# State-space loop with GpSimd summing the rotated products, outputs two chunks behind, and six homes for the chunk tables

## The chip, the cores and the metric

The kernel runs on one core of one Trainium2 chip. The metric is the device time of one execution in microseconds (us). The kernel before was timed three times: median 2097.96 us, from 2096.14 to 2098.98.

## The reference, cut to what matters

Two layers on x of 1 x 256 x 2048 (float32). Layer 0 is a gated linear recurrence beside sliding-window attention; layer 1, in which the change lies, is a grouped state-space model (S5) and a gated (GLU) projection. Each is followed by an MLP with a squared ReLU and a hidden width of 8192. The part that the change touches:

```python
bu = einsum('blgh,gph->blgp', u, b_bar)          # 128 groups of 16 channels, 64 complex states
_, h = lax.associative_scan(_linear_combine, (lam_bar, bu), axis=1)
y = real(einsum('blgp,ghp->blgh', h, c)) + d_skip * u
g = gelu(y) @ w_glu                              # 2048 x 4096
val, gate = split(g, 2)
x = x + val * sigmoid(gate)
```

## The kernel before, in words

All matrix products with the large weights take a weight block of 512 KB from HBM (`raw`), split it in a high part on ScalarE (`Wh`, line 1026) and a low part on VectorE (`Wl`, line 1388), and multiply with TensorE (lines 624 and 626 in the MLPs, 963 and 965 in the first GLU pieces). Such a split of unit (g, s) on ScalarE waits until TensorE has done the unit that used the same `Wh` buffer (`unit_done`).

**The state-space loop** stands between layer 0's MLP and the GLU projection. The 2048 channels go in 16 chunks, c = 0 to 15, of 8 groups each. Time steps are taken four at a time, so that the scan runs over 64 positions, and the complex decay is taken out by a rotation before the scan and put back after it. One chunk goes through these steps:

1. GpSimd scales the input, `s5_input` (line 2132), into `us2`, a ring of four.
2. TensorE, `s5_in` (line 915): 16 float32 products, which the trace shows as 32 matmuls, into the one bank `v_bank`.
3. VectorE, `s5_rotate` (1829, 1830): two multiplications with the chunk's cosines and sines into `ab`.
4. GpSimd, `s5_turned` (2139): their difference, `zb`.
5. VectorE, `s5_scan`: the scan (1838), with decays that ScalarE has written (`s5_decay`, 1303), then two multiplications (1843, 1844) back into `pp`, a ring of two.
6. TensorE, `s5_out` (928, 933): 8 direct products and 32 with `pp`, 80 matmuls in the trace, into the one bank `y_bank`. Of the 32 products, pairs share the same weights: the cosine and the sine product of one state part.
7. ScalarE, `s5_gelu` (1312), into `yb`, a ring of two.
8. SyncE stores `yb` to HBM (line 539), waits until it has landed, and loads it in another layout as `yt` (546), a ring of three. Before it loads `yt` of chunk c it waits for the low half of chunk c - 3 (`a2_ready`).
9. ScalarE, `s5_high` (1317): the high half of the GLU's operand in `A2`. GpSimd, `s5_low` (2144): its low half.

A chunk's tables (weights of steps 2 and 6, cosines and sines: `S_ALL` columns, 1 MB) are in one of five `slot` homes. SyncE reloads them in the same loop, line 515: after the store of chunk c it issues the load for chunk c + 5.

TensorE's order is in(0), in(1), and then for c = 1 to 15: in(c + 1), out(c - 1), and from c = 8 on `glu_piece(c - 8)`; then piece 8, out(15), and pieces 9 to 15. A piece is 8 matmuls of the GLU's first two column blocks. Pieces 0 to 3 need chunks 0 to 3 of `A2`, pieces 4 to 7 chunks 4 to 7, 8 to 11 chunks 8 to 11, and 12 to 15 chunks 12 to 15. Pieces 2u and 2u + 1 are one weight unit.

ScalarE's order in iteration c is decay(c + 1), gelu(c), high(c - 3), and after c = 9, 11 and 13 the high split of GLU unit 4, 5 or 6, which takes the `Wh` buffer of unit 0, 1 or 2. VectorE's order has the low splits of the same units:

```python
for c in range(KC):
    if c in (11, 13, 15):
        split(P_GLU + 1, (c - 11) // 2)
    if c + 1 < KC:
        s5_rotate(c + 1)
    s5_scan(c)
```

GpSimd's order is turned(c), input(c + 2), low(c - 4), and the last four low halves after the loop.

Of the kernel before, what the change touches and what calls it, by code (L numbers as in the profile page):

```python
# [29 lines left out]
ALU = mybir.AluOpType  # L30
AX = mybir.AxisListType

P = 128
D = 2048
L = 256
KC = D // P
# [5 lines left out]
HD = 64  # L42
# [7 lines left out]
NU = KC // UK  # L50
# [3 lines left out]
SH = 16  # L54
CT = 4
NC4 = L // CT
NSLOT = 5
S_IN, S_OUT, S_DIR, S_COS, S_SIN, S_ALL = 0, 512, 1024, 1280, 1536, 2048
TWO_PI_INV = 1.0 / (2.0 * math.pi)
MAGIC = 1.5 * 2.0 ** 23  # L60
# [69 lines left out]
def trunk_kernel(nc, x, mix_norm_e, w_in_e, conv_w, conv_b, lru_wa, lru_ba, lru_wx, lru_bx, lru_lambda,  # L130
# [4 lines left out]
    with ctx:  # L135
        def sb(name, shape, dt=F32, on=ctx):
            return on.enter_context(nc.sbuf_tensor(name, shape, dt))

        def sem(name):
            return ctx.enter_context(nc.semaphore(name))  # L140
# [6 lines left out]

        xT = sb("xT", [P, KC, L])
        with ExitStack() as o:
            slot = sb("slot", [P, NSLOT - 1, S_ALL], on=o)  # L150
        A1 = sb("A1", [P, KC, 2 * L], F32R)
        with ExitStack() as o:
            xc = sb("xc", [P, LC, L], on=o)
# [45 lines left out]
        kd = sb("kd", [P, NKV, L])  # L199
        vw = sb("vw", [P, 3, P])  # L200
        rsel = sb("rsel", [NH, NH, HD])
        cross = sb("cross", [P, 2, 2, L])
        sq = sb("sq", [P, 2, L])
        ss = sb("ss", [P, 2, L])
# [122 lines left out]
        s5_rho = sem("s5_rho")  # L327
        s5_g = sem("s5_g")
        s5_p = sem("s5_p")
        s5_y = sem("s5_y")  # L330
        s5_ge = sem("s5_ge")
        s5_hi = sem("s5_hi")
# [31 lines left out]
        def y_bank():  # L364

            return px[:, 2, 0:L].rearrange("p (t n) -> p t n", t=TPC)
# [13 lines left out]

        def slot_of(c):

            return slot[:, c % NSLOT, :] if c % NSLOT < NSLOT - 1 else slot_last[:, :]

        def cos_of(c):

# [57 lines left out]
        def _(sp):  # L444
# [72 lines left out]
            sp.wait_ge(kd_stored, 16)  # L517
            for j in range(2, 8):
                load_pair(g + 8 + j, w_down[0], (QTR - 1) * D, j * TW)
                if j - 2 < NSLOT:  # L520
                    load_slot(j - 2)
            def load_glu(u):

# [10 lines left out]

            for u in range(2 * NU):
                load_glu(u)
            for c in range(KC):
                sp.wait_ge(s5_ge, c + 1)
                sp.dma_start(y_d[c].rearrange("(t q) (j n) -> (q j) t n", t=TPC, j=CT), yb[:, c % 2])\
                    .then_inc(y_stored[c % 2], 16)  # L540
                if c + NSLOT < KC:
                    load_slot(c + NSLOT)
                sp.wait_ge(y_stored[c % 2], 16 * (c // 2 + 1))
                if c >= 3:
                    sp.wait_ge(a2_ready, 48 + c - 2)
                sp.dma_start(yt[:, c % 3, :], y_d[c]).then_inc(y_loaded[c % 3], 16)
                if c in (12, 14):
                    load_third((c - 12) // 2)
# [17 lines left out]
        def _(pe):  # L566
# [351 lines left out]

            def s5_out(c):

                pe.wait_ge(s5_p, c + 1)
                if c >= 1:
                    pe.wait_ge(s5_ge, c)
                direct = slot_of(c)[:, S_DIR:S_COS].rearrange("p (t n) -> p t n", t=TPC)
                for t in range(TPC):
                    for g in range(2):
                        own = slice(64 * g, 64 * g + 64)
                        mm(y_bank()[own, t, :], direct[own, t], us2[own, c % 4, t, :], start=True, stop=False)
                    for k, w, m in ((0, 0, 0), (0, 1, 1), (1, 1, 0), (1, 0, 1)):
                        for g in range(2):  # L930
                            own = slice(64 * g, 64 * g + 64)
                            n = S_OUT + (2 * t + k) * HD
                            last = mm(y_bank()[own, t, :], slot_of(c)[own, n:n + HD], pp[own, c % 2, w, t, m, 0:NC4],  # L933
                                      start=False, stop=((k, m) == (1, 1)))
                last.then_inc(s5_y, 1)

            def position_sum(squares, first, last):
# [40 lines left out]
            for c in range(1, KC):  # L978
                if c + 1 < KC:
                    s5_in(c + 1)  # L980
                s5_out(c - 1)
                if c >= 8:
                    glu_piece(c - 8)
            glu_piece(8)
            s5_out(KC - 1)
            for n in range(9, 4 * NU):
                glu_piece(n)

            phase(P_GLU + 2, 14, A2)
# [19 lines left out]
        def _(act):  # L1009
# [311 lines left out]
            root.inc(fn(rss[:, :], nv[:, 0:NC4], ACT.Sqrt))  # L1321
            act.preload_act_table(ACT.Gelu_apprx_tanh)
            s5_decay(0)
            for c in range(KC):
                if c + 1 < KC:
                    s5_decay(c + 1)
                s5_gelu(c)
                if c >= 3:
                    s5_high(c - 3)
                if c in (9, 11, 13):  # L1330
                    split(P_GLU + 1, (c - 9) // 2)
# [552 lines left out]
        def _(pool):  # L1884
# [249 lines left out]
            def s5_turned(c):  # L2134
# [3 lines left out]
                    pool.wait_ge(s5_g, c - 1)  # L2138
                tt(zb[:, c % 2], ab[:, c % 2, 0], ab[:, c % 2, 1, :, ::-1, :], ALU.subtract).then_inc(s5_z, 1)

            def s5_low(c):

                pool.wait_ge(s5_hi, c + 1)
                tt(A2[:, c, L:2 * L], yt[:, c % 3, :], A2[:, c, 0:L].bitcast(F32), ALU.subtract).then_inc(a2_ready, 1)
# [3 lines left out]
                s5_input(c)  # L2148
            for c in range(KC):
                s5_turned(c)  # L2150
                if c + 2 < KC:
                    s5_input(c + 2)
                if c >= 4:
                    s5_low(c - 4)
            for c in range(KC - 4, KC):
                s5_low(c)

            norm_squares(4, 0)
# [28 lines left out]
```

## Time and profile before

| | |
|---|---|
| median of 3 runs | 2097.96 us |
| the profiled execution | 2091.72 us |
| its span (first to last instruction) | 2089.9 us |
| mean TensorE clock granted in it | 0.991 |
| TensorE busy | 2037.5 us, 97% of the span |
| VectorE, ScalarE, GpSimd busy | 64%, 45%, 36% |
| first `s5_in` of the loop starts | 1098.5 us |
| GLU piece 12, the first that needs chunk 15, starts | 1188.1 us |

The profiled execution took 6.2 us less than the median of the timed runs. "Busy" counts compute instructions; matmuls are pipelined, so that TensorE's busy share is high wherever it has something queued. The granted clock is a fraction of 2.4 GHz: 1.00 is 2.4 GHz and 0.50 is 1.2 GHz. In the timeline a row gives the start, the duration, the engine and line, the tiles, and in brackets how long the engine was idle before, and what ended that.

### The profile page before, as it was taken

To read this page: it belongs to the slowest core of one execution; us is meant where nothing else is said; L and a number is where in the kernel's file an instruction comes from. 1 tells how busy PE (TensorE), PEld (TensorE's weight loads), DVE (VectorE), ACT (ScalarE), POOL (GpSimd) and SP (SyncE) were. 2 spreads that over 40 slices of the span, in tenths; PEclk is the share of its full clock that TensorE was granted. 3 is DMA by queue.
4 is the path that set the end of the run, shared out by engine and by line. 5 is a ranking of instruction groups with operands and counts; after the bars stand their busy time and mean duration, and the time that the engine had idled before them with its cause. 6 is when DMAs were issued, how large, how long until landed. Compare 5 with 4: busy or idle time off the path is not lost.

```text
span 2089.9 us, 37989 instructions
## 1 busy us (share of the span) xinstructions
PE 2037.5 (97%) x13983; PEld 1760.5 (84%) x13983; DVE 1340.3 (64%) x1507; ACT 940.4 (45%) x1244; POOL 743.4 (36%) x1094
## 2 busy tenths in 40 slices
PE   8989989999999999999998999999999999999998
PEld 7778878888888888888887888888888888888887
DVE  6876778655765566567667666676566556655653
ACT  6346644444443444434552344444444444444443
POOL 2053147898988898880235310000000000000000
PEclk9989999999999999999998999999999999999999
DMA  7534585666676666677886556656656666556564
GB/s 214 171 97 128 152 218 174 201 193 204 188 224 193 201 187 215 202 228 233 263 275 217 182 170 200 186 172 194 184 180 192 189 183 188 183 188 182 181 191 131
DMA packets 374604, 400.03 MB, mean 191 GB/s; under 512 B 23152, under 2 KB 367488, under 8 KB 370400
## 3 DMA queue, kind: packets, MB, share of 16 engines
q1 hardware_dynamic: 366912, 371.77, 57.9%
q0 software_dynamic: 5216, 24.52, 3.8%
q10 hardware_dynamic: 2368, 2.24, 0.3%
q8 instruction: 75, 1.23, 0.3%
q14 instruction: 33, 0.27, 0.0%
HBM read 371.87 MB, written 25.17 MB: 190 GB/s over the span
## 4 chain that ended last, share of the span: by engine, by line
PE 76%; POOL 14%; DVE 4%; issue 3%; ACT 2%; DMA 1%; ACTq 0%; DVEq 0%; POOLq 0%
PE ps L624 46%; PE ps L626 23%; DVE Wl L1388 1%; POOL t L2052 1%; PE px L933 1%; POOL stg L2055 1%; POOL t L2053 1%; POOL t L2051 1%; POOL t L2054 1%; POOL stg L2056 1%; PE px L915 1%; ACT Wh L1026 1%; PE ps L963 1%; POOL stg L2058 1%; POOL stg L2072 1%
## 5 line engine op out<-in xcount | busy, mean ns | idle before, releaser
L624 PE MATMUL ps<-A,Wh 128*128 128x512 f32 x5024 | 1768.4, 400 | 6.9 <-DVE Wl L1388 6.2
L626 PE MATMUL ps<-A,Wl 128*128 128x256 f32 x5024 | 1361.2, 281 | 0.0
L1388 DVE TENSOR_TENSOR Wl<-raw,Wh 128x1024 fp32r<-128x1024 f32 x660 | 840.8, 1286 | 594.4 <-ACT Wh L1026 587.6
L624 PEld LDWEIGHTS ps<-A,Wh 128*128 128x128 f32 x5024 | 928.1, 188 | 214.7 <-issue 9.1
L1026 ACT ACTIVATE Wh<-raw 128x1024 fp32r<-128x1024 f32 x660 | 689.1, 1057 | 774.3 <-PE ps L626 497.2
L626 PEld LDWEIGHTS ps<-A,Wl 128*128 128x128 f32 x5024 | 950.7, 189 | 28.5
L1938 POOL TENSOR_TENSOR sq<-xT 128x512 f32 (+1 forms) x23 | 31.6, 1376 | 293.2 <-DVE xT L1861 154.3
L1222 ACT ACTIVATE A<-cross 128x512 f32 (+1 forms) x64 | 40.4, 632 | 203.7 <-DVE cross L1777 203.7
L1459 DVE TENSOR_TENSOR cross<-ps,cross 128x512 f32<-128x512 f32 x161 | 110.1, 684 | 16.3 <-ACT cross L1031 16.1
L1031 ACT ACTIVATE cross<-ps 128x512 f32<-128x512 f32 x163 | 94.7, 581 | 14.7 <-PE ps L624 10.1
L1780 DVE TENSOR_TENSOR A<-cross,A 128x512 f32 (+1 forms) x64 | 47.6, 743 | 57.4 <-ACT A L1222 57.4
L1469 DVE TENSOR_TENSOR xT<-xT,cross 128x512 f32 (+1 forms) x72 | 54.3, 754 | 7.7 <-DVE cross L1459 6.6
L1777 DVE SCALAR_TENSOR_TENSOR cross<-cross 128x512 f32<-128x512 f32 x64 | 47.0, 734 | 2.2
L1775 DVE TENSOR_TENSOR cross<-cross,rs 128x512 f32<-128x512 f32 x64 | 46.7, 729 | 2.2
L2055 POOL TENSOR_TENSOR stg<-t 128x4 f32<-128x4 f32 (+2 forms) x96 | 44.7, 466 | 7.5
L2053 POOL TENSOR_TENSOR t<-stg 128x4 f32<-128x4 f32 (+2 forms) x96 | 43.9, 458 | 7.5
L2054 POOL TENSOR_TENSOR t<-stg 128x4 f32<-128x4 f32 (+2 forms) x96 | 42.7, 445 | 7.5
L2052 POOL TENSOR_TENSOR t<-stg 128x4 f32<-128x4 f32 (+2 forms) x96 | 41.7, 435 | 7.5
L2056 POOL TENSOR_TENSOR stg<-t 128x4 f32<-128x4 f32 (+2 forms) x96 | 43.5, 453 | 0.0
L1476 DVE SCALAR_TENSOR_TENSOR A<-xT,pcol,A (+1 forms) x32 | 29.7, 970 | 17.4 <-ACT A L1346 11.1
L2051 POOL TENSOR_TENSOR t<-stg 128x4 f32<-128x4 f32 (+2 forms) x96 | 38.1, 397 | 7.6
L1952 POOL TENSOR_TENSOR xc<-xb,pcol 128x512 f32<-128x512 f32 x4 | 7.7, 1936 | 85.2 <-DVE xb L1686 85.2
(341 smaller groups left out, 1414.0 us busy)
## 6 DMA issues: line engine op xcount, KB each, us to landing
raw<-in_w_up_dram SPq DMA_DIRECT2D x256, 512.0 KB, 4.0
raw<-in_w_down_dram SPq DMA_DIRECT2D x256, 512.0 KB, 3.8
raw<-in_w_glu_dram SPq DMA_DIRECT2D x64, 512.0 KB, 4.6
raw<-in_w_in_e_dram SPq DMA_DIRECT2D x52, 512.0 KB, 3.9
raw<-in_w_out_e_dram SPq DMA_DIRECT2D x32, 512.0 KB, 4.1
s_params<-stg POOLq DMA_DIRECT2D x16, 1024.0 KB, 6.1
slot<-s_params SPq DMA_DIRECT2D x13, 1024.0 KB, 7.2
slot_last<-s_params SPq DMA_DIRECT2D x3, 1024.0 KB, 8.2
```

What stands on the lines that cost most here:

```text
L624: wide = lambda: mm(ps[:, b + t, :], Wh[:, s, c, cols], A[:, k, :], start=(n == 0), stop=(n == KC - 1))
L626: half = lambda: mm(ps[:, b + t, 0:L], Wl[:, s, c, cols], A[:, k, 0:L], start=False, stop=False)
L1026: fn(Wh[:, s], raw[:, s], ACT.Copy).then_inc(hi_split, 1)
L1031: fn(cross[:, d], banks[:, :, L:2 * L], ACT.Copy).then_inc(crossed, 1)
L1388: tt(Wl[:, s], raw[:, s], Wh[:, s].bitcast(F32), ALU.subtract).then_inc(lo_split, 1)
L1459: tt(cross[:, d] if dest is None else dest, banks[:, :, 0:L], cross[:, d], ALU.add).then_inc(pair_read, 1)
L2051: link(tt(tmp[0][:, :, 0:n], c0, ct_, ALU.mult))
L2052: link(tt(tmp[1][:, :, 0:n], s0, st_, ALU.mult))
L2053: link(tt(tmp[2][:, :, 0:n], s0, ct_, ALU.mult))
L2054: link(tt(tmp[3][:, :, 0:n], c0, st_, ALU.mult))
L2055: tt(cos[:, :, n:2 * n], tmp[0][:, :, 0:n], tmp[1][:, :, 0:n], ALU.subtract)
L2056: link(tt(sin[:, :, 0, n:2 * n], tmp[2][:, :, 0:n], tmp[3][:, :, 0:n], ALU.add))
```

## The change

- GpSimd adds, in place, the cosine and the sine product of `pp` (`s5_unturned`, one 128 x 512 addition per chunk), in iteration c for chunk c - 1, between turned(c) and input(c + 2). TensorE's `s5_out` waits for this sum (`s5_sum`) and has 16 products with `pp` in place of 32.
- TensorE: out(c - 2) in place of out(c - 1) in iteration c, and pieces from c = 10 on in place of 8; after the loop out(14), piece 6, out(15), and pieces 7 to 15.
- ScalarE: the decays are written one iteration earlier, ahead of gelu(c) as decay(c + 2).
- GpSimd: low(c - 6) in place of low(c - 4); after the loop the sum of chunk 15 and six low halves.
- Six homes for the tables: the sixth lies over `cross`, `sq` and `ss` and is loaded after the norm's root is ready (`rss_ready`); in the loop the load for chunk c + 6 follows the store of chunk c.

VectorE's program, the places of the three splits on ScalarE and VectorE, and SyncE's wait for the low half of chunk c - 3 are unchanged.

```diff
-NSLOT = 5
+NSLOT = 6
...
-                if j - 2 < NSLOT:
+                if j - 2 < NSLOT - 1:
                     load_slot(j - 2)
...
             for u in range(2 * NU):
                 load_glu(u)
+            sp.wait_ge(rss_ready, 1)
+            load_slot(NSLOT - 1)
             for c in range(KC):
                 sp.wait_ge(s5_ge, c + 1)
...
             def s5_out(c):
 
-                pe.wait_ge(s5_p, c + 1)
+                pe.wait_ge(s5_sum, c + 1)
...
-                    for k, w, m in ((0, 0, 0), (0, 1, 1), (1, 1, 0), (1, 0, 1)):
+                    for k in range(2):
                         for g in range(2):
                             own = slice(64 * g, 64 * g + 64)
                             n = S_OUT + (2 * t + k) * HD
-                            last = mm(y_bank()[own, t, :], slot_of(c)[own, n:n + HD], pp[own, c % 2, w, t, m, 0:NC4],
-                                      start=False, stop=((k, m) == (1, 1)))
+                            last = mm(y_bank()[own, t, :], slot_of(c)[own, n:n + HD], pp[own, c % 2, 0, t, k, 0:NC4],
+                                      start=False, stop=(k == 1))
...
             for c in range(1, KC):
                 if c + 1 < KC:
                     s5_in(c + 1)
-                s5_out(c - 1)
-                if c >= 8:
-                    glu_piece(c - 8)
-            glu_piece(8)
+                if c >= 2:
+                    s5_out(c - 2)
+                if c >= 10:
+                    glu_piece(c - 10)
+            s5_out(KC - 2)
+            glu_piece(6)
             s5_out(KC - 1)
-            for n in range(9, 4 * NU):
+            for n in range(7, 4 * NU):
                 glu_piece(n)
...
             s5_decay(0)
+            s5_decay(1)
             for c in range(KC):
-                if c + 1 < KC:
-                    s5_decay(c + 1)
+                if c + 2 < KC:
+                    s5_decay(c + 2)
                 s5_gelu(c)
...
+            def s5_unturned(c):
+
+                pool.wait_ge(s5_p, c + 1)
+                both = pp[:, c % 2, :, :, :, 1:NC4 + 1]
+                tt(both[:, 0], both[:, 0], both[:, 1, :, ::-1, :], ALU.add).then_inc(s5_sum, 1)
...
             for c in range(KC):
                 s5_turned(c)
+                if c >= 1:
+                    s5_unturned(c - 1)
                 if c + 2 < KC:
                     s5_input(c + 2)
-                if c >= 4:
-                    s5_low(c - 4)
-            for c in range(KC - 4, KC):
+                if c >= 6:
+                    s5_low(c - 6)
+            s5_unturned(KC - 1)
+            for c in range(KC - 6, KC):
                 s5_low(c)
```

**TensorE, iteration 13, before:** in(14), out(12), and the start of piece 5.

```order
L915 MATMUL px<-us,slot_last 64x64 x16
L928 MATMUL px<-us,slot 64x64 x2
L933 MATMUL px<-pp,slot 64x64 x8
L928 MATMUL px<-us,slot 64x64 x2
L933 MATMUL px<-pp,slot 64x64 x8
L928 MATMUL px<-us,slot 64x64 x2
L933 MATMUL px<-pp,slot 64x64 x8
L928 MATMUL px<-us,slot 64x64 x2
L933 MATMUL px<-pp,slot 64x64 x8
L963 MATMUL ps<-A,Wh 128x512
```

The same iteration in the changed kernel, whose lines 921, 934, 939 and 969 are 915, 928, 933 and 963 of before: in(14), out(11), and the start of piece 3.

```order
L921 MATMUL px<-us,slot 64x64 x16
L934 MATMUL px<-us,slot_over_sums 64x64 x2
L939 MATMUL px<-pp,slot_over_sums 64x64 x4
L934 MATMUL px<-us,slot_over_sums 64x64 x2
L939 MATMUL px<-pp,slot_over_sums 64x64 x4
L934 MATMUL px<-us,slot_over_sums 64x64 x2
L939 MATMUL px<-pp,slot_over_sums 64x64 x4
L934 MATMUL px<-us,slot_over_sums 64x64 x2
L939 MATMUL px<-pp,slot_over_sums 64x64 x4
L969 MATMUL ps<-A,Wh 128x512
```

In the same place behind in(14) there is now the output of chunk 11 and not of chunk 12, with half the products of `pp`, and piece 3 and not piece 5.

**GpSimd, iterations 14 and 15 and what follows the loop, before:** turned (2139) and low halves (2144).

```order
L2139 TENSOR_TENSOR zb<-ab 128x512 [waits s5_g,s5_rot]
L2144 TENSOR_TENSOR A<-yt,A 128x256 [waits s5_hi]
L2139 TENSOR_TENSOR zb<-ab 128x512 [waits s5_g,s5_rot]
L2144 TENSOR_TENSOR A<-yt,A 128x256 [waits s5_hi] x5
```

The same place in the changed kernel: turned (2148), the sum (2154) and low halves (2159).

```order
L2148 TENSOR_TENSOR zb<-ab 128x512 [waits s5_g,s5_rot]
L2154 TENSOR_TENSOR pp<-pp 128x8x64 [waits s5_p]
L2159 TENSOR_TENSOR A<-yt,A 128x256 [waits s5_hi]
L2148 TENSOR_TENSOR zb<-ab 128x512 [waits s5_g,s5_rot]
L2154 TENSOR_TENSOR pp<-pp 128x8x64 [waits s5_p]
L2159 TENSOR_TENSOR A<-yt,A 128x256 [waits s5_hi]
L2154 TENSOR_TENSOR pp<-pp 128x8x64 [waits s5_p]
L2159 TENSOR_TENSOR A<-yt,A 128x256 [waits s5_hi] x6
```

The low halves of chunks 10 and 11 stood inside the loop, before the last turned or right behind it; now both stand behind the sum of chunk 15.

## Rows read from the trace of the kernel before

**Rows 1.** The profile's page, busy time by engine (share of span, instructions).

```profile
PE 2037.5 (97%) x13983; PEld 1760.5 (84%) x13983; DVE 1340.3 (64%) x1507; ACT 940.4 (45%) x1244; POOL 743.4 (36%) x1094
```

**Rows 2.** Busy time by window, 1130 to 1170: PE, PEld, DVE, ACT, POOL, clock, DMA.

```profile
1130.00:1140.00 10.00, 8.63 (x285) 8.39 (x281) 9.10 (x13) 2.34 (x6) 5.30 (x6) 1.00 0.94 291
...
1150.00:1160.00 10.00, 10.00 (x244) 9.07 (x241) 9.46 (x12) 3.40 (x7) 6.29 (x6) 1.00 0.91 311
...
```

**Rows 3.** Timeline of TensorE, one iteration: start us, us, engine, line, operation.

```profile
1151.84 1.15 PE L915 MATMUL px<-us,slot 64*64 64x64 f32 x32
1152.82 0.28 PE L928 MATMUL px<-us,slot 64*64 64x64 f32 x4
...
1155.25 0.50 PE L963 MATMUL ps<-A,Wh 128*128 128x512 f32 x1
...
1156.86 1.15 PE L915 MATMUL px<-us,slot 64*64 64x64 f32 x32
```

**Rows 4.** Timeline of VectorE, one iteration with a split.

```profile
1152.04 2.14 DVE L1388 TENSOR_TENSOR Wl<-raw,Wh 128x1024 fp32r<-128x1024 f32 x1 [0.26 <-ACT Wh L1026]
1154.10 0.68 DVE L1829 TENSOR_TENSOR ab<-px,slot 128x512 f32<-128x512 f32 x1
...
1155.30 1.22 DVE L1838 TENSOR_TENSOR_SCAN px<-px,zb 128x512 f32<-128x512 f32 x1
...
1157.16 0.68 DVE L1844 TENSOR_TENSOR pp<-px,slot 128x512 f32<-128x512 f32 x1
```

**Rows 5.** Timeline of GpSimd, the same iteration and the next.

```profile
1151.83 1.27 POOL L2139 TENSOR_TENSOR zb<-ab 128x512 f32<-128x512 f32 x1
1153.05 1.72 POOL L2132 TENSOR_TENSOR us<-us,rss 128x256 f32<-128x256 f32 x1
1156.13 0.74 POOL L2144 TENSOR_TENSOR A<-yt,A 128x256 fp32r<-128x256 f32 x1 [1.36 <-ACT A L1317]
...
1158.05 0.74 POOL L2132 TENSOR_TENSOR us<-us,rss 128x256 f32<-128x256 f32 x1
```

**Rows 6.** Timeline of ScalarE at the first split.

```profile
1150.37 0.39 ACT L1312 ACTIVATE yb<-px 128x256 f32<-128x256 f32 x1 [3.86 <-PE px L933]
...
1150.95 1.05 ACT L1026 ACTIVATE Wh<-raw 128x1024 fp32r<-128x1024 f32 x1
```

**Rows 7.** Timeline of SyncE's queue and TensorE: table reloads and the wait for one.

```profile
1115.47 0.51 SPq L515 DMA_DIRECT2D slot<-s_params  x1
...
1121.08 0.51 SPq L515 DMA_DIRECT2D slot<-s_params  x1
...
1128.30 1.15 PE L915 MATMUL px<-us,slot 64*64 64x64 f32 x32 [2.09 <-issue]
...
1143.59 0.51 SPq L515 DMA_DIRECT2D slot<-s_params  x1
```

**Rows 8.** Timeline of the loop's start: last product of chunk 0.

```profile
1107.13 0.68 DVE L1844 TENSOR_TENSOR pp<-px,slot 128x512 f32<-128x512 f32 x1
```

**Rows 9.** Timeline of the loop's end: products, stores, a load, projection.

```profile
1176.23 0.68 DVE L1844 TENSOR_TENSOR pp<-px,slot 128x512 f32<-128x512 f32 x1
1175.85 0.43 SPq L539 DMA_DIRECT2D s_y_d<-yb  x1
...
1178.10 0.33 SPq L546 DMA_DIRECT2D yt<-s_y_d  x1
...
1180.95 0.36 SPq L539 DMA_DIRECT2D s_y_d<-yb  x1
...
1188.13 0.53 PE L963 MATMUL ps<-A,Wh 128*128 128x512 f32 x1 [3.28 <-POOL A L2144]
```

**Rows 10.** Busy time and clock by window, a short wait and the loop's end.

```profile
1125.00:1129.00 4.00, 1.91 (x65) 1.80 (x62) 2.72 (x4) 1.17 (x3) 3.05 (x5) 1.00 0.99 299
...
1188.00:1190.00 2.00, 1.87 (x7) 1.64 (x8) 0.41 (x1) 1.99 (x3) 0.45 (x1) 0.60 0.78 269
1190.00:1192.00 2.00, 2.00 (x8) 1.71 (x8) 1.95 (x2) 0.51 (x1) 0.00 (x0) 0.54 0.05 9
```

More of the change, by code:

```diff
@@ L149, in trunk_kernel @@
         with ExitStack() as o:
-            slot = sb("slot", [P, NSLOT - 1, S_ALL], on=o)
+            slot = sb("slot", [P, 4, S_ALL], on=o)
         A1 = sb("A1", [P, KC, 2 * L], F32R)
@@ L201, in trunk_kernel @@
         rsel = sb("rsel", [NH, NH, HD])
+        with ExitStack() as o:
+            slot_over_sums = sb("slot_over_sums", [P, S_ALL], on=o)
         cross = sb("cross", [P, 2, 2, L])
@@ L329, in trunk_kernel @@
         s5_p = sem("s5_p")
+        s5_sum = sem("s5_sum")
         s5_y = sem("s5_y")
@@ L381, in slot_of @@
         def slot_of(c):
-            return slot[:, c % NSLOT, :] if c % NSLOT < NSLOT - 1 else slot_last[:, :]
+            n = c % NSLOT
+            return slot[:, n, :] if n < 4 else slot_last[:, :] if n == 4 else slot_over_sums[:, :]
         def cos_of(c):
```

## The prediction

> **What bounds the kernel now.** I began with the page. TensorE is busy for 97% of the span [rows 1], so a change counts only where TensorE waits or where its own work gets less. The change lies in the state-space loop, 90 of the 2090 us, and I read that stretch by windows, then as a timeline. The reader is to see three different limits in it.
>
> From 1130 to 1140 TensorE is not full (8.63 of 10 us), while the DMA engines are at a share of 0.94 and move 291 GB/s [rows 2]. What they move are the chunk tables. The reload for chunk 7 is issued at 1121.08 and in(7) starts at 1128.30, behind 2.09 us of idle that no engine ends: the table takes 7.2 us, and TensorE waits for it [rows 7]. The reloads for chunks 6 and 12 are issued at 1115.47 and 1143.59, which is 4.7 us per chunk; with y's store and load a chunk is 1.31 MB, and 1.31 MB at 291 GB/s is 4.5 us. So until about chunk 10 the reloads set the pace.
>
> From chunk 8 on there are GLU pieces too, and from 1150 to 1160 TensorE is full [rows 2]. An iteration is 5.02 us: 0.98 for in, 2.43 for out, 1.61 for the piece with its gaps [rows 3].
>
> VectorE needs about 3.7 us for a chunk: 1.2 for the rotation, and 1154.10 to 1157.84 for all of it [rows 4]. GpSimd's subtraction takes 1.27, its input 0.74 and its low half 0.74 [rows 5].
>
> The end is a latency: last product done at 1176.9, store(15) issued 1180.95, piece 12 starts at 1188.13 behind 3.28 us of idle [rows 9]. The start of piece 12 is the mark I use: what follows it is unchanged, so its shift is the kernel's.
>
> **The change, part by part.**
>
> *Fewer matmuls.* An out has 80 matmuls in 2.43 us, 30 ns each; 32 fall away: 0.97 us per chunk, 15.6 us over 16 chunks, if TensorE were the limit everywhere. An iteration with a piece becomes about 4.05 us (0.98, 1.46, 1.61). It is the limit from before in some 8 iterations only.
>
> *The sum on GpSimd.* It has the shape of the subtraction, so 1.27 us. It brings GpSimd to 1.27 + 1.27 + 0.74 + 0.74 = 4.0 us per chunk, below the reload's 4.5 to 4.7. It also stands before input(c + 2), which now can't end sooner than 2.1 us behind the last product of chunk c - 1; in takes 1 us then, and the rotation wants it 3.7 us behind that product. Cost zero in the steady part, hidden by VectorE's own work. Where VectorE and GpSimd hold each other up it would cost more: the split at 1152.04 takes 2.14 us, ending 1.1 us behind the subtraction that it overlaps, and the input takes 1.72 in place of 0.74 [rows 4, 5]. The rotation and scan rows keep their 0.68 and 1.22 us beside GpSimd's. By the Trainium skill (SBUF — State Buffer, "Who interferes with whom") the two engines lock a shared port pair for a whole instruction where VectorE has two SBUF inputs, and the later one stands still; by that rule each of the three splits could be held by up to one sum, together at most 3.8 us more. My schedule has GpSimd idle at two of the three, so I take nothing.
>
> *Start of the loop.* pp(0) is ready at 1107.8 as before [rows 8]. Its sum ends at 1109.1, input(3) at 1109.9, in(3) at 1111 to 1112, out(0) at 1114 to 1114.5. So the first reload of the loop, now that for chunk 6, goes out at about 1115.1, as before at 1115.47 [rows 7], though one fewer is needed: the sixth table is loaded while the DMA engines are idle.
>
> *The paced part.* Reload 12 goes out 6 steps later; by 4.55 us per step (between 4.5 and 4.7) that is 1142.4, and in(12) can start at 1149.6, against 1151.84 before. Then out(9), which now follows in(12), ends at about 1152.0. Before, out(9) ended at 1150.3, when its gelu starts [rows 6]. **Term 1: +1.7 us** for the same event, bounds -3.6 (VectorE's pace, rival B) and +3.7 (4.7 us steps and a landing 1 us later).
>
> *The splits.* This is what decides. VectorE's low split before rotate(12) needs ScalarE's high split, which stands behind gelu(9). Before, out(9) ran one iteration ahead of that and the wait was 0.26 us [rows 4]: gelu at 1150.37, high split at 1150.95, low split 1152.04. Now out(9) runs in TensorE's iteration 11, and in(13), next there, waits for rotate(12), which is behind the split. Besides, ScalarE's split overwrites `Wh` of unit 0, whose piece 1 now comes right behind out(9). So from the end of out(9): piece 1.5, ScalarE 1.1 and semaphores 0.15, VectorE's split 1.3 (2.14 - 0.85 for the overlap), rotate 1.2: in(13) starts 5.4 us behind out(9), of which TensorE idles 3.85. VectorE then goes through pp(11) 3.7 us behind rotate(12)'s start, sum(11) 1.35, input(14) 0.75, in(14) 0.95, out(11) 1.5: the next out(9)-like event comes 4.0 + 3.7 + 1.35 + 0.75 + 0.95 + 1.5 = 12.3 us later, for two chunks, against 10.0 before, twice 5.02 [rows 3]. From out(11) to in(15) it is 5.4 again, and then in, out(12), a piece and out(13), 1.0 + 1.45 + 1.5 + 1.45: out(13) ends 10.8 us behind out(11), its sum being in time. Behind out(13) come piece 5 and both splits once more, 4.05 us, then scan and products of chunk 15, 2.5: pp(15) is 6.6 us behind. In all, out(9) to pp(15) takes 12.3 + 10.8 + 6.6 = 29.7 us, before 1150.3 to 1176.9 = 26.6. **Term 2: +3.1 us**, bounds -1 (one wait less than I see) and +7 (each split also behind a sum).
>
> *The tail.* Before, 11.2 us lay between the end of pp(15) and piece 12 [rows 9]. Now the sum adds 1.35, then low(10), 0.75, for which SyncE's queue waits before it may load yt(13); behind that stand store(14), yt(14) 2.25 us behind it (as 1175.85 to 1178.10), a weight load, and store(15) 0.85 later; from store(15) to piece 12 are 7.2 us as before [rows 9]. With 0.4 to issue yt(13) this is 12.9 us. **Term 3: +1.7 us**, bounds -1 (store(15) bound by its gelu alone) and +4. Pieces 7 to 11 (five times 1.5) fill most of this, three pieces did before; they shorten nothing that piece 12 waits for.
>
> *The clock.* Before, 3.28 us of idle ahead of piece 12 were followed by windows at 0.60 and 0.54, so at the 1.2 GHz level; 2.09 us of idle ahead of in(7) left the clock at 1.00 [rows 7, 9, 10]. The new idle stretches of 3.85 us are on the far side of both, so I expect in(13), out(10) and in(15), out(12) at half speed: +1.2 us each where out is on the chain. In return TensorE has more pieces ahead of piece 12 and idles less there, which gives back some 1.9 us (4 us at half speed). **Term 4: +0.5 us**, bounds -2 and +3.
>
> Sum: 1.7 + 3.1 + 1.7 + 0.5 = +7.0 us. The profiled execution of 2091.72 would become 2098.7, and the median of 2097.96, which is what is predicted, 2105.
>
> **The rivals.**
>
> *A, TensorE's saving counts (faster).* If the high split waits for nothing that is late, the eight full iterations give back 0.97 us each, 7.8, and five pieces in place of three cover the 3.28 us of idle at the end: -11, 2087. It decides by one thing: whether low split 0 starts before TensorE is ready for in(13). For it speaks that TensorE was full there and VectorE waited for it; against it the order, in which in(13) can't pass out(9), piece 1, both splits and rotate(12). Chance 0.12.
>
> *B, the tables come sooner (no measurable change).* With six homes the reloads might keep to VectorE's 3.7 us or GpSimd's 4.0: pp(9) is then 9 x 3.7 + 0.8 us (the start's loss) behind pp(0), at 1141.9, in(12) 2.3 later, out(9) ends at 1146.7, term 1 is -3.6, and the sum +1.7: 2100. Against it: 291 GB/s at a share of 0.94 leaves no room for 1.31 MB in 4.0 us (328 GB/s). For it: one reload fewer. Chance 0.24.
>
> *C, the waits feed each other (much slower).* yt(c) waits for low(c - 3), now two iterations later on GpSimd, and the reload of c + 7 stands behind it in SyncE's queue. From reload to reload that is a circle over three chunks: 7.2 landing, 2.5 in and out, 1.6 input and low half behind the next out, 0.9 to issue: 12.2, or 4.07 us per chunk, below 4.55. Were landings at 9 us it would be 4.7 and the loop 3 to 5 us longer again: 2111. Chance 0.08.
>
> **How the numbers follow.** The forecast has 0.56: 2105, by its own bounds 2101 to 2110. About 0.2% (4.2 us) is what a measurement of this kernel can tell from no change. Faster by that: A, 0.12. The same: B, and the lower edge of the forecast, 0.26. Slower: the rest, 0.62. The range leaves out A and the far end of C: 2098 to 2110.
>
> **What would show it.** Right: in the changed trace the low splits follow ScalarE's split with waits of 2 us or more in place of 0.3; TensorE idles over 3 us ahead of in(13) and in(15); store(15) comes 5 us or more behind pp(15); the reloads still go out every 4.5 us. Wrong: iterations of 4.1 us from chunk 10 to 15, or reloads every 4.0. The prediction is wrong in its core if the idle ahead of in(13) is under 1 us.

## The result and the profile after

The changed kernel takes 2107.07 us (median of 7 runs, 2102.99 to 2109.69), the kernel before 2098.98 us beside it (median of 7, 2096.14 to 2101.49). The ratio is 1.0042, with a 95% interval of 1.0029 to 1.0054: slower by 0.4%. The profiled execution of the changed kernel took 2107.38 us, with a mean granted clock of 0.982 in place of 0.991.

The page of the changed kernel, its span and the busy line:

```profile
span 2105.6 us, 36981 instructions
...
PE 2035.3 (97%) x13471; PEld 1757.6 (83%) x13471; DVE 1336.2 (63%) x1507; ACT 941.6 (45%) x1244; POOL 758.4 (36%) x1110
```

TensorE has the 512 matmuls fewer that the change takes away, and GpSimd 16 instructions more, 15 us in all [rows 1]. TensorE's busy time fell by 2.2 us only, and not by the 15.6 that the missing matmuls would take at full clock: part of the loop ran at half clock, as the windows below show. The span grew by 15.7.

What lies ahead of the loop is the same code in both kernels, but its length differs from one execution to the next: the norm's root is ready between 1097 and 1106 us in the profiled executions of this case. So I measure the loop from the multiplication that ends the root to the last wide matmul of piece 15. Everything behind that matmul took 894.4 to 894.8 us in every one of these executions. First the kernel before, then the changed one:

```profile
1097.41 0.23 DVE L1432 TENSOR_TENSOR rss<-rss,nw 128x64 f32<-128x64 f32 x1
...
1195.13 0.40 PE L963 MATMUL ps<-A,Wh 128*128 128x512 f32 x1
```

```profile
1102.81 0.23 DVE L1441 TENSOR_TENSOR rss<-rss,nw 128x64 f32<-128x64 f32 x1
...
1211.16 0.40 PE L969 MATMUL ps<-A,Wh 128*128 128x512 f32 x1
```

From start to start that is 97.7 us before (97.72) and 108.4 after (108.35): the loop is **10.6 us** longer, and the other 5 us of the spans' difference lie ahead of it. Below, "root to last piece" means this stretch. It too comes from one profiled execution of each kernel and varies by some microseconds, as the experiments show; the timed ratio is the measure of what a change costs. To compare a moment with one of before, 5.40 us (1102.81 - 1097.41) are taken off.

The second and third split of VectorE in the kernel before (the first is in [rows 4]):

```profile
1162.16 2.16 DVE L1388 TENSOR_TENSOR Wl<-raw,Wh 128x1024 fp32r<-128x1024 f32 x1 [0.35 <-ACT Wh L1026]
...
1172.29 2.15 DVE L1388 TENSOR_TENSOR Wl<-raw,Wh 128x1024 fp32r<-128x1024 f32 x1 [0.37 <-ACT Wh L1026]
```

VectorE's timeline in the changed kernel, the three splits and the last product:

```profile
1162.19 1.23 DVE L1397 TENSOR_TENSOR Wl<-raw,Wh 128x1024 fp32r<-128x1024 f32 x1 [5.42 <-ACT Wh L1034]
...
1175.70 1.23 DVE L1397 TENSOR_TENSOR Wl<-raw,Wh 128x1024 fp32r<-128x1024 f32 x1 [4.97 <-ACT Wh L1034]
...
1188.32 1.22 DVE L1397 TENSOR_TENSOR Wl<-raw,Wh 128x1024 fp32r<-128x1024 f32 x1 [4.07 <-ACT Wh L1034]
...
1191.33 0.68 DVE L1853 TENSOR_TENSOR pp<-px,slot 128x512 f32<-128x512 f32 x1
```

These are the rows that decide. Where VectorE waited 0.26 [rows 4], 0.35 and 0.37 us for ScalarE's high split, it now waits 5.42, 4.97 and 4.07 us, and behind the first two waits stand a rotation and a scan, behind the third the scan of chunk 15. ScalarE shows why:

```profile
1159.46 0.39 ACT L1320 ACTIVATE yb<-px 128x256 f32<-128x256 f32 x1 [2.92 <-PE px L939]
...
1161.10 1.06 ACT L1034 ACTIVATE Wh<-raw 128x1024 fp32r<-128x1024 f32 x1 [0.95 <-PE ps L971]
...
1196.19 0.38 ACT L1320 ACTIVATE yb<-px 128x256 f32<-128x256 f32 x1 [6.78 <-PE px L939]
```

The gelu of chunk 9 comes first in ScalarE's order and starts at once when out(9) is done. The high split behind it then waits 0.95 us more, for the last narrow matmul of piece 1 (line 971), since that piece reads the `Wh` buffer that the split overwrites. (The last row is the gelu of chunk 15.) TensorE's rows are the other side of it:

```profile
1141.22 1.94 PE L921 MATMUL px<-us,slot 64*64 64x64 f32 x32 [2.41 <-DMA slot<-s_params]
...
1156.87 1.15 PE L921 MATMUL px<-us,slot 64*64 64x64 f32 x32
...
1164.76 1.65 PE L921 MATMUL px<-us,slot 64*64 64x64 f32 x32 [3.76 <-DVE ab L1839]
...
1178.27 1.54 PE L921 MATMUL px<-us,slot 64*64 64x64 f32 x32 [3.75 <-DVE ab L1839]
...
1193.32 0.48 PE L934 MATMUL px<-us,slot 64*64 64x64 f32 x4 [3.05 <-POOL pp L2154]
...
1205.70 0.47 PE L969 MATMUL ps<-A,Wh 128*128 128x512 f32 x1 [0.85 <-POOL A L2159]
```

TensorE is idle for 3.76 us ahead of in(13) and 3.75 ahead of in(15), for the rotation that stands behind the split, and for 3.05 ahead of out(15). In return it waits only 0.85 us ahead of piece 12, where it waited 3.28 [rows 9].

Busy time by window (PE, PEld, DVE, ACT, POOL, clock, DMA) shows what such waits do to the clock:

```profile
1120.00:1124.00 4.00, 3.38 (x64) 3.38 (x66) 2.52 (x5) 0.66 (x2) 2.94 (x3) 0.50 0.66 182
1140.00:1143.00 3.00, 1.78 (x34) 1.81 (x36) 1.54 (x3) 0.59 (x1) 3.00 (x3) 0.72 1.04 371
1160.00:1165.00 5.00, 1.24 (x14) 0.88 (x14) 2.81 (x4) 1.21 (x2) 1.26 (x3) 1.00 0.97 340
1165.00:1169.00 4.00, 4.00 (x80) 3.93 (x77) 3.96 (x6) 0.70 (x2) 2.20 (x3) 0.57 0.40 166
1206.00:1210.00 4.00, 4.00 (x25) 3.49 (x24) 2.84 (x3) 3.30 (x5) 0.02 (x1) 1.00 0.46 139
```

After the idle stretch that ends at 1164.76 the clock is at 0.57, near the 1.2 GHz level, for the 80 matmuls that follow; behind piece 12 it is at 1.00, where it was at 0.60 and 0.54 before [rows 10].

SyncE's queue, the reloads of chunks 6 and 12, then the last stores of `yb` and loads of `yt`:

```profile
1120.61 0.50 SPq L519 DMA_DIRECT2D slot<-s_params  x1
...
1147.73 0.50 SPq L519 DMA_DIRECT2D slot<-s_params  x1
...
1194.02 0.33 SPq L552 DMA_DIRECT2D yt<-s_y_d  x1
...
1194.40 0.43 SPq L545 DMA_DIRECT2D s_y_d<-yb  x1
...
1197.60 0.33 SPq L552 DMA_DIRECT2D yt<-s_y_d  x1
...
1198.46 0.51 SPq L545 DMA_DIRECT2D s_y_d<-yb  x1
```

And GpSimd at the end, the sum of chunk 15 and the low halves of chunks 10 and 11:

```profile
1192.08 1.18 POOL L2154 TENSOR_TENSOR pp<-pp 128x512 f32<-128x512 f32 x1 [5.87 <-DVE pp L1853]
1193.22 1.41 POOL L2159 TENSOR_TENSOR A<-yt,A 128x256 fp32r<-128x256 f32 x2
```

The reloads still go out every 4.52 us (27.12 us for six). The tail reads as a queue: sum(15), the low halves, then yt(13) at 1194.02 and store(14), and store(15) only at 1198.46, 2.3 us behind the start of its gelu at 1196.19.

### The profile page after: what moved, and what is told of

It is laid out like the page before. It is cut to its first block, busy times and chain, and to the rows that moved or that the text cites. A ratio compares the mean times of both kernels' runs of the same rounds, so it can differ in the third digit from the quotient of the medians.

```text
span 2105.6 us, 36981 instructions
## 1 busy us (share of the span) xinstructions
PE 2035.3 (97%) x13471; PEld 1757.6 (83%) x13471; DVE 1336.2 (63%) x1507; ACT 941.6 (45%) x1244; POOL 758.4 (36%) x1110
## 4 chain that ended last, share of the span: by engine, by line
PE 72%; POOL 14%; DVE 5%; issue 3%; DMA 3%; ACT 2%; SPq 0%; ACTq 0%; DVEq 0%; POOLq 0%
PE ps L630 44%; PE ps L632 22%; DVE Wl L1397 2%; POOL t L2063 1%; POOL t L2062 1%; ACT Wh L1034 1%; POOL stg L2064 1%; POOL t L2060 1%; DMA s_y_d<-yb 1%; POOL stg L2065 1%; POOL t L2061 1%; PE px L921 1%; DMA raw<-in_w_up_dram 1%; PE ps L969 1%; POOL t L2078 1%
## 5 line engine op out<-in xcount | busy, mean ns | idle before, releaser
L2063 POOL TENSOR_TENSOR t<-stg 128x4 f32<-128x4 f32 (+2 forms) x96 | 50.1, 522 | 7.5
L2062 POOL TENSOR_TENSOR t<-stg 128x4 f32<-128x4 f32 (+2 forms) x96 | 44.2, 461 | 7.5
L2060 POOL TENSOR_TENSOR t<-stg 128x4 f32<-128x4 f32 (+2 forms) x96 | 39.2, 408 | 7.6
L921 PE MATMUL px<-us,slot 64*64 64x64 f32 x384 | 18.8, 267 | 21.3 <-DVE ab L1839 10.5
```

The costliest lines, as they stand in the source:

```text
L2060: link(tt(tmp[0][:, :, 0:n], c0, ct_, ALU.mult))
L2062: link(tt(tmp[2][:, :, 0:n], s0, ct_, ALU.mult))
L2063: link(tt(tmp[3][:, :, 0:n], c0, st_, ALU.mult))
```

## The experiments

My theory: the time goes into the three splits, whose ScalarE half now stands behind an output two chunks late and a piece two iterations late. Rivals: the sum itself costs it (a longer chain, or the port that it shares with VectorE), the tail behind sum(15) costs it, or the tables and their six homes do.

### Splits one iteration later, and VectorE's third behind the loop

```diff
-                if c in (11, 13, 15):
-                    split(P_GLU + 1, (c - 11) // 2)
+                if c in (12, 14):
+                    split(P_GLU + 1, (c - 12) // 2)
...
                 s5_scan(c)
+            split(P_GLU + 1, 2)
```

> The changed kernel, with VectorE's low splits of GLU units 4, 5 and 6 moved: ahead of rotate(13) and rotate(15) and behind the loop, in place of ahead of rotate(12), rotate(14) and scan(15). Theory S (the splits stall the loop, since the high splits wait for an out and a piece that now come one or two iterations later): VectorE's idle time ahead of its splits in the loop falls from 14.5 us in all to under 3, TensorE's idle stretches of 3.75 us ahead of in(13) and in(15) go, and the time falls by 8 to 13 us, to 2094 to 2099. Rival G (GpSimd's sum and the reloads set the pace and the splits only sit where the time is lost): under 3 us, 2104 or more.

Measured: 2097.24 us (2095.61 for the kernel before, timed beside it), ratio 1.0004 [0.9992, 1.0017], root to last piece 96.2 us. In its trace, VectorE's splits, the gelu and the store of chunk 15, and TensorE's piece 12:

```profile
1157.97 2.20 DVE L1397 TENSOR_TENSOR Wl<-raw,Wh 128x1024 fp32r<-128x1024 f32 x1 [0.39 <-ACT Wh L1034]
...
1167.41 1.40 DVE L1397 TENSOR_TENSOR Wl<-raw,Wh 128x1024 fp32r<-128x1024 f32 x1
...
1175.07 1.22 DVE L1397 TENSOR_TENSOR Wl<-raw,Wh 128x1024 fp32r<-128x1024 f32 x1
...
1179.33 0.39 ACT L1320 ACTIVATE yb<-px 128x256 f32<-128x256 f32 x1 [3.18 <-DMA s_y_d<-yb]
...
1182.85 0.51 SPq L545 DMA_DIRECT2D s_y_d<-yb  x1
...
1190.38 0.77 PE L969 MATMUL ps<-A,Wh 128*128 128x512 f32 x1 [4.24 <-POOL A L2160]
```

Waits of 5.42, 4.97 and 4.07 us became one of 0.39, and the loss is gone from the time. This is one move in VectorE's order; the sum, the lag and the homes are all still there. So the splits hold the loss.

The trace also shows what limits this kernel in their place. From gelu(9) to the end of pp(15) it takes 19.9 us, where the kernel before took 26.5 and the changed kernel 32.5: the loop is now 6.6 us shorter than before the change. But from there to piece 12 it takes 15.2 us in place of 11.2, and TensorE waits 4.24 us ahead of it. SyncE's queue stores `yb` of a chunk, waits until it has landed and loads `yt`, one chunk after the other: gelu(15) waits 3.18 us for an earlier store, since `yb` is a ring of two, and its own store is issued only 3.5 us behind its start. Most of what the shorter loop gains is lost there.

### The same move in the kernel before, as a control

> The kernel before with VectorE's three splits one iteration later (ahead of rotate(13), rotate(15), behind the loop), a control: by theory S the move is worth 8 us in the changed kernel since the outs are late there, and here, where VectorE waits 0.3 us for ScalarE, it gives 0 to 3 us (the last split off the chain). If the move pays by itself, whatever the outs do: 6 us or more.

```profile
1165.59 1.26 DVE L1388 TENSOR_TENSOR Wl<-raw,Wh 128x1024 fp32r<-128x1024 f32 x1
...
1175.61 1.26 DVE L1388 TENSOR_TENSOR Wl<-raw,Wh 128x1024 fp32r<-128x1024 f32 x1
...
1184.54 1.42 DVE L1388 TENSOR_TENSOR Wl<-raw,Wh 128x1024 fp32r<-128x1024 f32 x1
```

The splits lost their short wait and most of their long form (1.26, 1.26 and 1.42 us in place of 2.14 to 2.16), and the ratio is 1.0000 [0.9986, 1.0014], with root to last piece at 99.4 us. Later splits are worth nothing that shows by themselves; in the changed kernel they are worth what the change took.

### The lag without the sum

The changed kernel with 32 products of `pp` per output again, and no sum; outputs, pieces and low halves keep their new places.

```diff
-                pe.wait_ge(s5_sum, c + 1)
+                pe.wait_ge(s5_p, c + 1)
...
-                    for k in range(2):
+                    for k, w, m in ((0, 0, 0), (0, 1, 1), (1, 1, 0), (1, 0, 1)):
...
-                if c >= 1:
-                    s5_unturned(c - 1)
...
-            s5_unturned(KC - 1)
```

> The changed kernel without the sum on GpSimd: outputs two chunks behind, with all 32 products of pp as in the kernel before, which wait for the products and not for a sum. Theory S: the place of the outs costs, not the sum; an out is 0.97 us longer, but a sum of 1.2 us falls out of the chain from split to split, so the time is that of the changed kernel within 2 us, 2105 to 2109. Rival M (TensorE's fewer matmuls count for something that hides a larger loss): slower by up to 15 us, 2110 to 2122. Rival G (the sum on GpSimd is the cost): near the kernel before, 2097 to 2101.

```profile
1165.14 1.23 DVE L1397 TENSOR_TENSOR Wl<-raw,Wh 128x1024 fp32r<-128x1024 f32 x1 [6.32 <-ACT Wh L1034]
...
1181.54 1.23 DVE L1397 TENSOR_TENSOR Wl<-raw,Wh 128x1024 fp32r<-128x1024 f32 x1 [6.41 <-ACT Wh L1034]
...
1195.76 1.23 DVE L1397 TENSOR_TENSOR Wl<-raw,Wh 128x1024 fp32r<-128x1024 f32 x1 [5.48 <-ACT Wh L1034]
```

Ratio 1.0056 [1.0039, 1.0072], root to last piece 110.3 us. The loss is there without any sum, with the same three waits, each 0.9 to 1.4 us longer, which fits an output with 32 matmuls more, 0.97 us at full clock. Beside the lag, the sum is not what costs.

### The later splits without the sum

> The changed kernel with the splits one iteration later and without the sum (outs two behind, all 32 products). By theory S the shorter outs are worth something once the splits don't stall: an iteration with a piece is 5.0 us in place of 4.1, tables at 4.6, so 3 to 6 us above the kernel with the splits one iteration later. If reloads alone set the pace: no difference within 2 us.

This is the first experiment with the edit of the last one. Ratio 1.0007 [0.9995, 1.0019]; root to last piece 99.2 us; waits at the splits 1.32, 1.31 and 0.99 us. I had expected the missing saving to show in the time, and it did not: against 1.0004 [0.9992, 1.0017] with the sum, 512 matmuls fewer, 15.6 us of TensorE's work, have no effect that these intervals can show. Each of them is 2.5 us wide to either side, so a gain of some 3 us, as the two traces differ (96.2 and 99.2 us), is not excluded.

The traces say where the rest goes. With the sum gelu(15) starts 77.3 us behind the root, without it 85.7, and in the kernel before 83.1; so the shorter outputs do bring the loop forward. From gelu(15) to piece 12 it is the other way round, 11.0 us with the sum and 8.0 without (7.6 before): the chunks that come earlier wait for the stores and loads of `y` in SyncE's queue, as the rows of chunk 15 under the first experiment show. These are single executions; the two other kernels with the sum and with later splits (below) have gelu(15) at 78.7 and 81.1.

### The sum alone, in the kernel before

Outputs one chunk behind, low halves four behind, and the sum of chunk c - 1 between turned(c) and input(c + 2).

```diff
-                pe.wait_ge(s5_p, c + 1)
+                pe.wait_ge(s5_sum, c + 1)
...
-                    for k, w, m in ((0, 0, 0), (0, 1, 1), (1, 1, 0), (1, 0, 1)):
+                    for k in range(2):
...
                 s5_turned(c)
+                if c >= 1:
+                    s5_unturned(c - 1)
```

> The kernel before with the sum on GpSimd alone: out(c - 1) waits for the sum of chunk c - 1 and has 16 products of pp, all else (outputs one chunk behind, low halves four behind, five homes, pieces from c = 8) as before. By the theory that the sum and the shorter outs are sound and the place of the outs is what costs: no stall at the splits (VectorE waits 1 us or less there), 4.5 to 4.6 us per chunk in place of 5.02 in the iterations with pieces, a tail 0.3 us longer: 1 to 4 us below the kernel before. Rival G (the sum on GpSimd costs): 3 us or more above it.

Ratio 1.0078 [1.0065, 1.0091], root to last piece 112.3 us: the slowest of all, on the other side of what I expected. One turn of the loop, of GpSimd, TensorE and ScalarE:

```profile
1154.02 0.74 POOL L2151 TENSOR_TENSOR A<-yt,A 128x256 fp32r<-128x256 f32 x1 [3.01 <-ACT A L1318]
1154.72 1.27 POOL L2140 TENSOR_TENSOR zb<-ab 128x512 f32<-128x512 f32 x1
1155.95 1.18 POOL L2146 TENSOR_TENSOR pp<-pp 128x512 f32<-128x512 f32 x1
1157.18 0.33 PE L929 MATMUL px<-us,slot 64*64 64x64 f32 x4 [1.19 <-POOL pp L2146]
...
1158.85 0.39 ACT L1313 ACTIVATE yb<-px 128x256 f32<-128x256 f32 x1 [4.42 <-PE px L934]
...
1159.13 0.41 ACT L1318 ACTIVATE A<-yt 128x256 fp32r<-128x256 f32 x1
...
1159.61 0.73 POOL L2151 TENSOR_TENSOR A<-yt,A 128x256 fp32r<-128x256 f32 x1 [1.80 <-ACT A L1318]
```

GpSimd's low half of one chunk holds up turned and the sum (0.70 + 1.23 + 1.23 us), the output follows the sum (1.67), then the gelu and the high half of three chunks back (0.76), and that releases the next low half: 1154.02 to 1159.61, a closed circle of 5.6 us per chunk, above the 4.5 of the tables (the turns ahead of it, from out to out at 1143.60, 1150.38 and 1157.18, took 6.8). In the change the output is two chunks behind and the low half six, and its reloads keep to 4.5 us: the circle is open there. Which of the two opens it was not tried. The sum, then, can't be judged without them.

### The low halves of chunks 10 and 11 ahead of sum(15), alone and with the later splits

```diff
+            for c in range(KC - 6, KC - 4):
+                s5_low(c)
             s5_unturned(KC - 1)
-            for c in range(KC - 6, KC):
+            for c in range(KC - 4, KC):
                 s5_low(c)
```

> The changed kernel, with the low halves of chunks 10 and 11 ahead of the sum of chunk 15 on GpSimd. Theory T (the loop's tail is longer because SyncE's store of chunk 14 is queued behind a load that waits for low half 10, which waits behind the last sum): the store of chunk 15 follows its gelu by 0.4 us and not by 2.3, and the time falls by 1.5 to 2.5 us, to about 2105. Rival: the tail is bound by the gelu of chunk 15 and the layout change through HBM alone, no change within 1 us.

> Both edits of the two kernels above. Theories S and T together: 10 to 15 us below the changed kernel, 2092 to 2097, and so below the kernel before. If the splits alone gain and the tail doesn't: as the first. If neither: 2104 or more.

The first gave 1.0048 [1.0031, 1.0066], root to last piece 102.7 us, the second 1.0011 [0.9999, 1.0022], 99.2 us; both missed what I expected. In the first trace the tail did get shorter:

```profile
1192.63 0.38 ACT L1320 ACTIVATE yb<-px 128x256 f32<-128x256 f32 x1 [5.57 <-PE px L939]
...
1193.04 0.90 SPq L545 DMA_DIRECT2D s_y_d<-yb  x1
```

store(15) follows its gelu by 0.4 us, where it took 2.3, and from pp(15) to piece 12 are 11.4 us in place of 13.7. But neither pair (1.0048 beside 1.0042, 1.0011 beside 1.0004) shows a gain in the time. The tail's 2.3 us are seen in the trace and not confirmed by the timed runs; the intervals are about as wide as the effect. In the second trace not even that comes: with the later splits store(15) goes out 3.8 us behind its gelu, though the low halves are ahead of the sum. Gelu(15) starts at 1186.05, store(14) is issued at 1186.09, and store(15) waits behind the landing of that and the load of yt(14). There the queue is full by itself, whatever the low halves do.

### Six homes alone, in the kernel before

```diff
-NSLOT = 5
+NSLOT = 6
...
-                if j - 2 < NSLOT:
+                if j - 2 < NSLOT - 1:
...
+            sp.wait_ge(rss_ready, 1)
+            load_slot(NSLOT - 1)
```

> The kernel before with six homes for the tables and nothing else. Theory: each table comes a chunk earlier, the 3.5 us that TensorE waits for tables of chunks 7 to 9 mostly go: 2 to 4 us below the kernel before. Rival: the reloads are bound by bytes, the idle comes back at chunks 10 and 11: within 1 us of it.

Ratio 0.9989 [0.9979, 0.9998], 2094.32 us beside 2097.32, root to last piece 95.6 us. Of the two parts tried alone in the kernel before, the sum and the homes, this one helps, by 0.1%, with an interval that just excludes one. The tables and their homes are not what costs.

### The input ahead of the sum

The later splits, and in GpSimd's loop input(c + 2) before the sum of c - 1.

> The changed kernel with the splits one iteration later, and input(c + 2) ahead of the sum of chunk c - 1 on GpSimd. If the sum ahead of the input costs in the first iterations (TensorE idles 2.34 us ahead of in(3) and stays at the 1.2 GHz level until chunk 5): the idle ahead of in(3) goes, the clock rises earlier, and the time falls by 1 to 3 us against the same kernel without this edit. If the tables set the pace anyway: same within 1 us.

Ratio 1.0001 [0.9992, 1.0010], root to last piece 97.0 us. In the trace in(3) starts behind 1.69 us of idle in place of 2.34, and this was worth nothing that can be measured beside 1.0004: what comes earlier at the loop's start then waits for a table (TensorE is idle for 2.80 us ahead of in(9) and 2.40 ahead of in(11), for their tables).

### Pieces and splits late

Two kernels take the pieces out of the iterations (from c = 12 on, one piece between out(14) and out(15)), put ScalarE's first split behind gelu(13), and all others, all of VectorE's and all but one of the third block's loads behind the loop. The first does this to the changed kernel with the two low halves ahead of sum(15). The second does it to the kernel before with six homes: no sum, outputs one chunk behind.

```diff
-                if c >= 8:
-                    glu_piece(c - 8)
-            glu_piece(8)
+                if c >= 12:
+                    glu_piece(c - 12)
+            glu_piece(4)
             s5_out(KC - 1)
-            for n in range(9, 4 * NU):
+            for n in range(5, 4 * NU):
...
-                if c in (9, 11, 13):
-                    split(P_GLU + 1, (c - 9) // 2)
+                if c == 13:
+                    split(P_GLU + 1, 0)
...
-                if c in (11, 13, 15):
-                    split(P_GLU + 1, (c - 11) // 2)
```

> The changed kernel with the low halves of chunks 10 and 11 ahead of the last sum, pieces from c = 12 on (0 to 3 in the loop, 4 between out(14) and out(15), 7 ahead of piece 12), ScalarE's high split of unit 4 behind gelu(13), all other high and all low splits behind the loop, and the third-block loads behind them. Theory: no split stalls VectorE, and seven pieces cover the 9 to 11 us from out(15) to the low half of chunk 15, where 4.2 us of idle were left with the splits moved one iteration: piece 12 starts 80 to 86 us behind the norm's root (88.4 there), and the time is 3 to 8 us below the kernel before. Rival: what follows waits for the splits and loads that are now late, and the time is that of the kernel before within 2 us or above.

> The kernel before with six homes, and pieces and splits as late as in the kernel above; outputs one chunk behind, no sum, low halves four behind. By the same theory 4 to 9 us below the kernel before, and within 2 us of the kernel above: the sum and the two-chunk lag are worth nothing. If the sum's fewer matmuls are worth something: 3 us or more slower than the kernel above.

The first gave 0.9992 [0.9979, 1.0005], root to last piece 95.5 us: no gain that shows, where I had expected 3 to 8 us. The second gave 0.9981 [0.9969, 0.9993], 2091.83 us beside 2095.65, root to last piece 93.8 us: at the lower edge of what I expected, faster than both kernels of this case, and without the sum. It lies 0.1% below the first, with intervals that overlap. The fastest kernel tried thus has the sixth home and neither the sum nor the lag. Its interval overlaps that of the six homes alone, and no kernel had late pieces with five homes, so what the late pieces add isn't shown.

## Why the prediction was right, point by point

The forecast was 2105 us and slower, the measurement is 2107.07, inside the range. Its mechanism holds, and the ratio alone would not show that: the first experiment and its control do. That the number came within 2 us is in part luck, since Term 1 alone differs by more than that between executions.

*Fewer matmuls, worth nothing.* Right for the changed kernel's time. I had TensorE as the limit in "some 8 iterations only"; with the splits out of the way the saving still shows nothing in the time (1.0004 with it, 1.0007 without), though the loop up to gelu(15) gets shorter in the trace. What my text did not have is that SyncE's stores and loads of `y` would then take it back. Rival A fell by the mark that I gave it: the idle ahead of in(13) is 3.76 us, not under 1.

*The sum at no cost.* Right with the lag: 1.18 us each (1.27 predicted), and 1.0056 without it against 1.0042 with it. It is right only because of the lag and the later low halves; alone it closes a circle of 5.6 us per chunk. None of the three splits met a GpSimd instruction (I had GpSimd idle at two of them), and they took 1.22 to 1.23 us where they had taken 2.14 to 2.16 beside the subtraction. In the kernel with the sum alone VectorE's split met two of GpSimd's instructions:

```profile
1165.89 1.27 POOL L2140 TENSOR_TENSOR zb<-ab 128x512 f32<-128x512 f32 x1
...
1166.09 2.14 DVE L1389 TENSOR_TENSOR Wl<-raw,Wh 128x1024 fp32r<-128x1024 f32 x1 [0.83 <-ACT Wh L1027]
...
1167.11 2.17 POOL L2146 TENSOR_TENSOR pp<-pp 128x512 f32<-128x512 f32 x1
```

The split began 0.2 us behind the subtraction and took 2.14 us for 1.23, ending 1.07 us behind it; the sum, next on GpSimd, took 2.17 for 1.18 and ended 1.05 us behind the split. The Trainium skill (SBUF — State Buffer, "Who interferes with whom") says that a VectorE instruction with two inputs in SBUF contends with a GpSimd instruction that reads SBUF, that the shared port pair is an exclusive lock, and that the order of issue decides who blocks. These rows agree: each of the two ends about its own length, less some 0.15 us, behind the one that was there first. In the changed kernel the 3.8 us that this rule could have added did not come. With the splits one iteration later they meet again: two of the sums took 2.19 and 2.10 us there.

*Start of the loop, paced part (Term 1, +1.7).* Gelu(0) came where predicted (1114.4 by before's clock), reload 6 at 1115.21 (about 1115.1 predicted), reload 12 at 1142.33 (1142.4 predicted). The pace of the tables was right to 0.1 us over six steps, and rival B fell with it. But in(12) followed at 1151.47 and not at 1149.6, since table 11 was late, TensorE was idle for 2.50 us ahead of in(11) and ran at half clock behind that. Gelu(9), the mark of this term, lies 3.7 us later than before, at its upper bound. In three kernels of the experiments whose order is the same up to there (the later splits, the low halves moved, and both) it lies 0.3, 0.3 and 3.5 us later. So the size of this term differs by more than 3 us from one execution to the next, and the kernel before has one execution to compare with; the mean of the four is 1.9 us, beside 1.7 predicted.

*The splits (Term 2, +3.1, with half speed +5.5).* From gelu(9) to the end of pp(15) are 32.5 us in place of 26.5: **+6.0**. In the kernel with the low halves moved this stretch is 32.5 us again. Waits and idle came as derived: 3.76 and 3.75 us ahead of in(13) and in(15) for 3.85, and in(13) starts 5.3 us behind out(9) for 5.4 (whose parts, as I listed them, add up to 5.25). The term was undersized by 0.5 us once the half clock is counted (I put +2.4 for that in Term 4). It lies between out(11) and out(13): their gelus are 12.6 us apart, for 10.8 and 1.2 of half clock; from gelu(9) to gelu(11) are 13.5, for 12.3 and 1.2, as derived.

*The tail (Term 3, +1.7).* 13.7 us in place of 11.2: +2.5, so undersized by 0.8. store(15) came 6.45 us behind pp(15). The queue is the one that I named, but between store(14) and yt(14) lie 3.2 us and not 2.25.

*The clock (Term 4, +0.5).* It has two parts. The half speed behind both idle stretches came (0.57), inside Term 2. From piece 12 to the last piece are 5.5 us in place of 7.0: 1.5 given back, for 1.9 predicted. So piece 12, whose shift I had called the kernel's, moved by 12.2 us, and the end of the loop by 10.6.

The terms add up to 3.69 + 6.01 + 2.47 - 1.54 = 10.6 us in this pair of executions, the loop's difference. With the mean of the four executions for Term 1 it is 8.9. The medians differ by 8.1, and 7.0 was forecast. Rival C, the waits that feed each other, did not come: the reloads held 4.52 us. What my text did not have is where the loss could be taken back, though its own words had it: VectorE's splits one iteration later.

## What to carry to other kernels

Where each engine's order is written by hand, moving one stage by an iteration moves every wait that was keyed to it: go through the instructions that stand behind those waits on the other engines (here the weight splits, which had nothing to do with the stage that was moved) and move them too. Before counting work that is saved on the busiest engine, check who ends its waits in that stretch; 15.6 us of TensorE's work were worth nothing that the time shows here, while a table home, which cost a few lines, was worth about 2 us. When the wait is gone, look for the next one: here the loop got shorter and the chain of stores and loads behind it longer. And a stretch between two marks inside one trace told more than that trace's total, whose first half alone varied by 8 us; but it varies too (108.4 us in the changed kernel and 102.7 with the two low halves moved, whose ratios, 1.0042 and 1.0048, can't be told apart), and only the timed runs say what a change is worth.

## What the runs showed of the hardware that I had not expected

The granted clock fell after shorter idle stretches than I had reckoned with. Before, 2.09 us of idle left it at 1.00 [rows 7, 10]; in the changed kernel 2.41 us ahead of in(9) brought its 32 matmuls to 1.94 us in place of 1.15 at once, and the window around it to 0.72. From 1120 to 1124 TensorE was busy for 3.38 of 4 us and the clock was still at 0.50, where in the kernel before it had come up by about 1110, which is 1115.4 by this clock.

The length of the idle stretch alone doesn't decide. This is in(9) in the kernel with the input ahead of the sum, then in the first kernel with late pieces:

```profile
1141.44 1.15 PE L921 MATMUL px<-us,slot 64*64 64x64 f32 x32 [2.80 <-DMA slot<-s_params]
```

```profile
1141.87 1.79 PE L921 MATMUL px<-us,slot 64*64 64x64 f32 x32 [2.09 <-DMA slot<-s_params]
```

Behind 2.80 us of idle the 32 matmuls took 1.15 us, at full clock; behind 2.09 us they took 1.79, and the 2 us from there on have a granted clock of 0.55. Why the same kind of gap costs nothing at one place and half the clock at another stays open here.
